# Gate projections of a merge moved into the attention stages, branch chunks packed in pairs, transposes and row maxima in other instructions

**Profile.** The page is one execution under the profiler, slowest core; times in us unless marked ns, Lnnn a source line. Parts: engine busy times, 40 slices in busy tenths (PEclk is TensorE's granted clock), DMA queues, the critical chain, the costliest instruction groups (busy, mean ns, idle before and its releaser), DMA issues.

```text
span 1935.3 us, 38995 instructions
## 1 busy us (share of the span) xinstructions
PE 1872.0 (97%) x14078; PEld 1755.2 (91%) x14078; DVE 1375.9 (71%) x2408; ACT 871.7 (45%) x1310; POOL 19.4 (1%) x40
## 2 busy tenths in 40 slices
PE   9999999999999999989889999999999999999998
PEld 8999999988999999978789999999999988887886
DVE  5677887865787844347666659996777778886565
ACT  4343434354434345364344445454444434444554
POOL 0000000010000000000000000000000000000000
PEclk9999999999999999889989999999999999999999
DMA  5546564423455525310046534555554545555554
GB/s 200 185 131 188 176 189 132 162 87 124 159 188 180 176 89 183 120 55 1 1 147 201 175 120 163 166 173 181 165 167 164 176 142 173 172 173 178 188 192 141
DMA packets 80420, 294.29 MB, mean 152 GB/s; under 512 B 8976, under 2 KB 9136, under 8 KB 79968
## 3 DMA queue, kind: packets, MB, share of 16 engines
q1 hardware_dynamic: 79632, 290.03, 45.9%
q0 software_dynamic: 720, 3.32, 0.5%
HBM read 292.26 MB, written 1.05 MB: 152 GB/s over the span
## 4 chain that ended last, share of the span: by engine, by line
PE 83%; DVE 13%; ACT 3%; issue 1%; DMA 0%; SPq 0%; DVEq 0%; ACTq 0%
PE ps L484 18%; PE ps L433 18%; PE ps L435 17%; PE ps L434 17%; DVE m L407 3%; PE ps L439 2%; PE ps L1571 2%; DVE m L1474 1%; PE ps L518 1%; DVE m L1470 1%; DVE m L582 1%; DVE m L1478 1%; PE ps L819 1%; ACT m L395 1%; PE ps L818 1%
## 5 line engine op out<-in xcount | busy, mean ns | idle before, releaser
L433 PE MATMUL ps<-m,m 128*128 128x256 f32 x3312 | 953.1, 288 | 29.6 <-DVE m L407 12.0
L434 PE MATMUL ps<-m,m 128*128 128x256 f32 x3312 | 942.4, 285 | 0.0
L435 PE MATMUL ps<-m,m 128*128 128x256 f32 x3312 | 942.3, 285 | 0.0
L407 DVE TENSOR_TENSOR m<-m,m 128x1024 fp32r<-128x1024 f32 x546 | 663.1, 1222 | 371.9 <-ACT m L395 370.5
L395 ACT ACTIVATE m<-m 128x1024 fp32r<-128x1024 f32 x546 | 573.6, 1051 | 233.5 <-PE ps L435 231.7
L433 PEld LDWEIGHTS ps<-m,m 128*128 128x128 f32 x3312 | 640.5, 193 | 38.8 <-issue 21.4
L434 PEld LDWEIGHTS ps<-m,m 128*128 128x128 f32 x3312 | 640.6, 193 | 0.6 <-issue 0.2
L435 PEld LDWEIGHTS ps<-m,m 128*128 128x128 f32 x3312 | 640.0, 193 | 0.0
L484 PE MATMUL ps<-m,m 128*128 128x512 f32 x1536 | 360.1, 394 | 2.0 <-DVE m L1669 2.0
L484 PEld LDWEIGHTS ps<-m,m 128*128 128x128 f32 x1536 | 287.1, 189 | 61.8 <-issue 2.1
L1630 ACT ACTIVATE m<-m 128x256 fp32r (+1 forms) x128 | 53.4, 418 | 204.0 <-PE ps L484 196.1
(11 more groups left out here) (225 smaller groups left out, 1222.5 us busy)
## 6 DMA issues: line engine op xcount, KB each, us to landing
m<-stream SPq DMA_DIRECT2D x546, 512.0 KB, 3.3
m<-alibi_t POOLq DMA_DIRECT2D x1, 1536.0 KB, 10.5
m<-con SPq DMA_DIRECT2D x1, 1417.0 KB, 10.6
m<-xT SPq DMA_DIRECT2D x1, 1024.0 KB, 4.9
y<-m SPq DMA_DIRECT2D x4, 256.0 KB, 2.6
m<-wcmpk POOLq DMA_DIRECT2D x1, 512.0 KB, 5.2
m<-wcmpv POOLq DMA_DIRECT2D x1, 512.0 KB, 5.6
m<-fin POOLq DMA_DIRECT2D x1, 512.0 KB, 5.3
```

Of the source, the lines that this page charges most:

```text
L407: nc.vector.tensor_tensor(w_lo[:, r, :], raw[:, r, :], w_hi[:, r, :].bitcast(F32), ALU.subtract)\
L433: nc.tensor.matmul(out, lhs[0], rhs[0], start=start, stop=False, **kw)
L434: nc.tensor.matmul(out, lhs[0], rhs[1], start=False, stop=False, **kw)
L435: return nc.tensor.matmul(out, lhs[1], rhs[0], start=False, stop=stop, **kw)
```

**Starting point.**

| what | value |
| --- | --- |
| time, median of 3 | 1934.39 us |
| the profiled execution's own time | 1937.23 us |
| its span in the profile | 1935.3 us |
| TensorE matmuls (PE) | 1872.0 us busy, 97% |
| VectorE (DVE) | 1375.9 us, 71% |
| ScalarE (ACT) | 871.7 us, 45% |
| chain that ended last | PE 83%, DVE 13%, ACT 3%, issue 1% |
| high halves (line 395), 546 | 1051 ns each |
| low halves (line 407), 546 | 1222 ns each |
| merge stage | from about 980 to 1098 us |

**Reference program.**

```python
def hybrid_mixer(h, ...):
    proj = h @ w_in
    ...
    o_sb = stick_breaking_attention(...)          # 8 heads
    o_nsa = nsa_attention(...)                    # 8 heads, compressed + selected + window keys
    o_hg = hgrn2_recurrence(qh, log(f), 1.0 - f, i)
    o_hg = rms_norm(o_hg, hgrn_norm) * silu(hg_g)
    gm = jax.nn.sigmoid(merge_g).reshape(B, T, 3, D_MODEL)   # merge_g: 3072 columns of proj
    m = gm[:, :, 0] * (o_sb @ w_sb) + gm[:, :, 1] * (o_nsa @ w_nsa) + gm[:, :, 2] * (o_hg @ w_hg)
    return m @ w_out
```

**Patch.** The 24 gate chunks come ahead of all branch chunks in the stream. Eight are multiplied inside the stick-breaking stage, four beside the nsa heads (a quarter of a chunk for each head), twelve in the recurrence and around it, in place of filler. ScalarE copies each raw gate out of PSUM (`gate_act`), and three sigmoids follow later. The branch chunks hold two feature tiles of one branch each: 12 full ones, where there were 8 and 8 half-filled. `transposed` uses the transpose instruction with the identity; the attention scores are added and reduced in one instruction for each of two column ranges, with signs turned. Around the norms, ScalarE's square root comes ahead of a chunk split, VectorE splits two chunks before the norm and one behind it, and low halves of `h` are made between its tiles.

```diff
     def transposed(out, v, unit):
-        return nc.tensor.matmul(out, v, unit, start=True, stop=True)
+        return nc.tensor.transpose(out, v, unit)
...
     def norm_act(act, n, source, base, hb=None, counts="part", first_chunks=0, last=None):
+        act.wait_ge(sum_ready, n + 1)
+        nc.scalar.activation(norm_t[:, :], ps[:, 7, 0:T], ACT.Sqrt, bias=eps[:, 0:1], scale=1.0 / D).then_inc(rms_ready, 1)
         if last is not None:
             walk_act(act, Step(last - 1), 1, 0)
-        act.wait_ge(sum_ready, n + 1)
-        nc.scalar.activation(norm_t[:, :], ps[:, 7, 0:T], ACT.Sqrt, bias=eps[:, 0:1], scale=1.0 / D).then_inc(rms_ready, 1)
...
     def norm_dve(dve, dc, n, weight, hb=None):
         for k in range(KD):
...
+            if hb is not None and k % 2 and k >= 3:
+                low((k - 3) // 2)
...
     def soft_dve(...):
-            nc.vector.scalar_tensor_tensor(a_s[:, p, :], ps[:, 4 + p, 0:SC3], SCALE, bias(st), ALU.mult, ALU.add).then_inc(s_read, 1)
-            dve.wait_ge(s_read, st.lin(1, base + 1))
-            nc.vector.tensor_reduce(a_max[:, p, 0:1], a_s[:, p, 0:P], AX.X, ALU.max, negate=True)
-            nc.vector.tensor_reduce(a_max[:, p, 1:2], a_s[:, p, P:SC3], AX.X, ALU.max,
-                                    negate=True).then_inc(max_ready, 1)
+            for c, (lo, hi) in enumerate(((0, P), (P, SC3))):
+                ins = nc.vector.tensor_tensor_reduce(a_s[:, p, lo:hi], ps[:, 4 + p, lo:hi], bias(st)[:, lo:hi], -SCALE,
+                                                     3e38, ALU.add, ALU.min, a_max[:, p, c:c + 1])
+            ins.then_inc(s_read, 1)
...
+    def gate_pe(pe, g, lo=0, hi=KD):
+
+        if lo == 0 and g >= 2:
+            pe.wait_ge(gate_raw, g - 1)
+        r = arrived(pe, Step(g), 1, CH["gm"])
+        for k in range(lo, hi):
+            ins = exact(ps[:, gate_bank(g), 0:T], wt(r, k), (h_hi[:, k, :], h_lo[:, k, :]), k == 0, k == KD - 1)
+        if hi == KD:
+            ins.then_inc(chunk_done, 1)
+
+    def gate_act(act, g):
+
+        act.wait_ge(chunk_done, CH["gm"] + g + 1)
+        nc.scalar.activation(gate_tile(g), ps[:, gate_bank(g), 0:T], ACT.Copy).then_inc(gate_raw, 1)
+        split_hi(act, Step(g), 1, CH["gm"] + RING)
+
+    def gate_dve(dve, g):
+        walk_dve(dve, Step(g), 1, CH["gm"])
...
     def stick_pe(pe, base, n, q, k, v):
         for j in range(n):
             scores(j)
-        keep_clock_pe(10, 2)
+            if j % 2:
+                gate_pe(pe, j // 2)
+        gate_pe(pe, 4)
         for j in range(n):
             sums_behind(j)
-        keep_clock_pe(4, 2)
+            if j % 4 == 3:
+                gate_pe(pe, 5 + j // 4)
         for j in range(n):
             values(j)
+            if j == 3:
+                gate_pe(pe, 7)
...
+    def gates_beside_pe(pe, s):
+        gate_pe(pe, 8 + s // 4, s % 4 * 2, s % 4 * 2 + 2)
...
     def hg_pe(pe):
...
-            if lv >= 1:
-                keep_clock_pe(3, 7)
+            gate_pe(pe, 14 + lv, 0, KD // 2)
...
             ins.then_inc(lv_scored, 1)
+            gate_pe(pe, 14 + lv, KD // 2, KD)
...
     def merge_pe(pe):
+        for e, (i, m) in enumerate(BR):
+            if i == 3:
+                pe.wait_ge(z_ready, ZB["merge"] + m + 1)
+                down(pe, arrived(pe, Step(e), 1, CH["br"]), ez[m % 2], m == 0, m == KD - 1)
+                continue
...
+            r = arrived(pe, Step(e), 1, CH["br"])
+            up(pe, r, ps[:, branch_bank(e), 0:T], 0, 4, (oT_hi, oT_lo), 4 * i, inc=False)
+            up(pe, r, ps[:, branch_bank(e), T:2 * T], 4, 4, (oT_hi, oT_lo), 4 * i)
```

More of the change, by code:

```diff
@@ L122, in chunk_plan @@
     for name, n in [("sc", 4 * KD), ("ffn0", 3 * NF), ("qkv", 24), ("wo", KD), ("ffn1", 3 * NF),
-                    ("p_split", 16), ("p_tok", 6), ("p_feat", 16), ("merge", 6 * KD),
+                    ("p_split", 16), ("p_tok", 6), ("p_feat", 16), ("gm", 3 * KD), ("br", 20),
                     ("pq", KD), ("peer", 2 * NKEY)]:
@@ L135 @@
 GSCALE = 2.0 ** 14
+BR = ((0, 0), (1, 0), (0, 1), (1, 1), (2, 0), (2, 1), (0, 2), (3, 0), (1, 2), (3, 1), (2, 2), (0, 3), (3, 2), (1, 3),
+      (3, 3), (2, 3), (3, 4), (3, 5), (3, 6), (3, 7))
+BRANCHES = [e for e, (i, _) in enumerate(BR) if i < 3]
 def build(nc, stream, xT, par, con, alibi_t, wg, wcmpk, wcmpv, peT, subk, fin2, y):
@@ L247, in build @@
     alibi = s_.take(8, SC3)
+    h_lf = s_.take(4, T)
+    O_BLK = s_.at
     blk_k, blk_v = s_.take(16, 2, CMP), s_.take(16, 2, 32)
-    h_lf = s_.take(4, T)
-    hq, hf, hi, hg = (hfeat[:, 4 * i:4 * i + 4, :] for i in range(4))
+    sg0, sg12 = at(O_BLK, KD, T), at(A0, 2 * KD, T)
+    part = at(O_ATT + 4 * T, 2, T)
+    hq, hf, hg, hi = (hfeat[:, 4 * i:4 * i + 4, :] for i in range(4))
     g_ = Area(SCR)
@@ L255, in build @@
     h_tmp = at(O_ATT + 16 * P, 4, T)
-    g2_ = Area(A0, O_ATT - 2 * D)
+    g2_ = Area(A0 + 2 * KD * T, O_ATT - 2 * D)
     lv_q, lv_k = g2_.take(2, 4 * P), g2_.take(2, 4 * P)
@@ L362, in build @@
     HB = {"moba": 0, "sb": 16, "nsa": 24, "end": 40}
-    MB = {b: b - 8 * (b > HB["sb"]) for b in HB.values()}
     TB = {HB["moba"]: 0, HB["nsa"]: 16}
@@ L580, in norm_dve, with low @@
             dve.wait_ge(h_part, hb)
+        def low(k):
+            dve.wait_ge(hi_part, hb + k + 1)
+            nc.vector.tensor_tensor(h_lo[:, 2 * k:2 * k + 2, :], h_f[:, 2 * k:2 * k + 2, :],
+                                    h_hi[:, 2 * k:2 * k + 2, :].bitcast(F32), ALU.subtract).then_inc(h_part, 1)
         for k in range(KD):
@@ L587, in norm_dve, with split_z @@
             return
[L588 to L591, removed]
+        low(3)
         dve.wait_ge(h_part, hb + 4)
-    def split_z(dve, dc, st, name, per, n, late=None):
+    def split_z(dve, dc, st, name, per, n, last=False):
         dve.wait_ge(z_full, st.lin(1, ZB[name] + 1))
@@ L603, in split_z @@
         nc.vector.tensor_tensor(z_lo, z_f, z_hi.bitcast(F32), ALU.subtract).then_inc(z_ready, 1)
-        if late is not None:
-            walk_dve(dve, st, *late)
-        if st.s >= 1:
+        if st.s >= 1 and not last:
             walk_dve(dve, st, a, b)
@@ L642, in one @@
             nc.vector.tensor_tensor(z_f, silu_o, conv_u, ALU.mult).then_inc(z_full, 1)
-            split_z(dve, dc, st, name, 3, n, late=(a, b) if last else None)
+            split_z(dve, dc, st, name, 3, n, last)
         steps(dve, dc, 0, n - 2, 2, one, first=2, per=5)
@@ L675, in one @@
             nc.vector.tensor_tensor(z_f, conv_g, bank(par, 0), ALU.mult).then_inc(z_full, 1)
-            split_z(dve, dc, st, "sc", 4, KD, late=(a, b) if last else None)
+            split_z(dve, dc, st, "sc", 4, KD, last)
         steps(dve, dc, 0, KD - 1, 6, one)
@@ L841, in head_stages_pe, with heads_pe @@
         return scores, turn, values
-    def heads_pe(pe, base, n, k, v, q=None):
+    def heads_pe(pe, base, n, k, v, q=None, beside=None):
         scores, turn, values = head_stages_pe(pe, base, k, v, q)
@@ L849, in one @@
                 scores(st)
-            if st.s in (1, 2):
-                keep_clock_pe(2, 2)
+            if beside is not None and st.s < n:
+                beside(pe, st.s)
             if 2 <= st.s <= n + 1:
@@ L865, in copy_weights, with soft_act @@
         nc.scalar.activation(a_t[:, st.mod(2), :], ps[:, 6 + st.mod(2), 0:SC3], ACT.Copy).then_inc(et_copied, 1)
-    def soft_act(act, base, n, loop=True):
+    def soft_act(act, base, n, loop=True, beside=None):
         def one(st):
@@ L870, in one @@
             if st.s < n:
-                act.wait_ge(max_ready, st.lin(1, MB[base] + 1))
+                act.wait_ge(s_read, st.lin(1, base + 1))
                 if TB[base] + st.s >= 2:
@@ L880, in one @@
                 copy_weights(act, base, prev(st, 2))
+            if beside is not None:
+                beside(act, st.s)
         steps(act, None, 0, n, 2, one, first=2 if loop else n)
@@ L884, in soft_act, with soft_dve @@
         one(Step(n + 1))
-    def soft_dve(dve, dc, base, n, bias, out, loop=True):
+    def soft_dve(dve, dc, base, n, bias, out, loop=True, beside=None):
         def score(st):
@@ L910, in one @@
                 rows(prev(st, 3))
+            if beside is not None:
+                beside(dve, st.s)
         steps(dve, dc, 0, n, 2, one, first=4 if loop else n, per=1)
@@ L914, in soft_dve, with gate_tile, gate_bank @@
             one(Step(j))
+    def gate_tile(g):
+        return sg0[:, g, :] if g < KD else sg12[:, g - KD, :]
+    def gate_bank(g):
+        return (2 if g < 14 else 6) + g % 2
+    def gate_pe(pe, g, lo=0, hi=KD):
[12 more added lines that the diff above has]
+        walk_dve(dve, Step(g), 1, CH["gm"])
     def stick_pe(pe, base, n, q, k, v):
@@ L945, in stick_pe, with clock_beside_pe, gates_beside_act, gates_beside_dve @@
             scores(j)
-        keep_clock_pe(10, 2)
+            if j % 2:
+                gate_pe(pe, j // 2)
+        gate_pe(pe, 4)
         for j in range(n):
             sums_behind(j)
-        keep_clock_pe(4, 2)
```

(211 more changed lines are left out.)

14 lines of the change are left out of this document (4 added, 10 removed).

**Effect.** New time over old: 0.9769, so faster.

The kernel takes 1890.06 us (median of 4, 1887.13 to 1891.64) where the kernel before took 1934.35 us in the same comparison: ratio 0.9769, 95% interval 0.9752 to 0.9786, so 44 us faster. The profiled execution is the fastest of the four and spans 1885.3 us, 50.0 less than the 1935.3 of before.

The account below looks back on a forecast made before the run. The prediction took TensorE to bound the merge and moba heads. Merge and attention together 39 us, moba heads 6, turns elsewhere 3 and norms 18 sum to 66 us saved, giving 1868 us, between 1842 and 1896.

Parts of the forecast that it names:

- the norms: At five norms, two low halves and a high half leave the chain, with an earlier low half of h: 18 us.
- the moba heads: Moba heads: as many turns as the nsa heads and bound by TensorE too, so about 6 us gained.
- turns elsewhere: Turns outside the attention stages and moba heads: 3 us gained.
- The merge loses 64 us and attention grows by 25: Merge: 576 gate matmuls leave, 64 us; attention: grows about 20 plus 5 for late gate chunks; together about 39 us gained.
- cheaper turns: Attention stages: the transpose instruction saves an estimated 10 us of the 27.0 us that turns take as plain float32 matmuls.
- Turns as transposes: Turns by transpose instruction: 10 us in the attention stages, about 6 in the moba heads, 3 elsewhere.
- The rival that gate chunks would stall the attention chains by 55 us on top of 20: Attention stages: every gate chunk's splits stall in series, 55 us on the 20; turns no cheaper, another 16; 1950 us; slower 0.04.

**Why the prediction came true in its direction and fell short in its size.**

The main cause is that the gate projections moved out of a stage that TensorE bounds into stages where it had idle and filler time. Put alone into the kernel before, with the packed branch chunks, this move gave 24 us (1911.13 against 1935.07); left out of the change, it cost 25.6 (1915.67 against 1890.06). That is more than half of the 44 us. All the rest alone, the transposes, the shorter maximum and the new order around the norms, gave 19.7 (1915.67 against 1935.39), so the two parts add up to 43.7. Alone, the move shortens the end of the recurrence and the merge by 69.8 us (140.3 to 70.5) and lengthens the three attention stages by 42.1. In an FFN of this kernel 63 chunks of 24 matmuls, those behind the first three, take 183.3 us, so a chunk costs 2.91 us. By the matmul counts 23 of the 24 gate chunks went into the three attention stages and one stayed in the last stage. The 23 are 66.9 us of work; as the stages grew by 42.1, some 25 us fell into time that was idle or filled before. It covers least beside the nsa heads, where TensorE was already busy: four chunks, 11.6 us of work, cost 9.6. It covers most in the levels of the recurrence, where eleven chunks, 32.0 us, cost 18.6; the eight in the stick-breaking stage, 23.3 us, cost 13.9.

Three things stay open. No run has the moved gates without the packed branch chunks; the last stage lost 2.9 us more than the 66.9 of the moved work, and how much of the gain is the packing's is not shown. The granted clock of the stick-breaking stage rose with the gates from 0.84 to 1.00, which by the means is at most 5 us (an estimate: 0.16 of its 31.8 us), so part of what was covered there may be clock and not idle time. And the change also unrolls VectorE's loop over the moba heads; no run parts this from the shorter maximum.

The forecast was 1868 us, between 1842 and 1896; 1890 lies in the range, 22 above the forecast. By the stages of the two traces most of this lies at the norms: the mixer gave 35.5 us of 39, the moba heads and the turn-out behind them 6.8 where 6 were forecast, projections and compression 2.7 where 3 were forecast for turns elsewhere, and the norms nothing of 18. The terms of the forecast:

- The merge loses 64 us and attention grows by 25: net 39, or 29 without the 10 that it put to cheaper turns. The mixer's four stages fell from 258.8 to 223.3 us with everything, 35.5, and by 27.7 with the gates alone. This step held in its net, and partly by luck, as two misses cancel. With the gates alone the last stage lost 69.8 us and not 64: the forecast had put all 1056 matmuls of the merge into the 118 us from 980 us on, but 73 of them run before and 24 behind. And the attention stages grew by 42.1 us, where the forecast without cheaper turns makes 35.
- Turns as transposes: 10 in the attention stages, 6 in moba and 3 elsewhere, 19 in all. Undoing them alone cost 14 us (1904.34). The direction was right and the size a third too high. In the mixer they gave 10.3 us (233.6 to 223.3), 4.8 of it in the nsa stage, beside the gate chunks. In the moba heads the 5.3 us came out near the 6 by luck: transposes with the old maximum made that stage 7 us longer (48.2), the shorter maximum with plain turns 1.5 us shorter (39.7), and only the two together gave 35.9.
- The norms: 18 us, because two low halves (2.27 us) and one high half (1.04 us) of chunks stood in the chain there. This is the step that failed: the new order alone gave 1.2 us of 1935, with an interval that includes none. The rows did leave the chain, but at each of them another path ended hardly earlier. The two low halves stood ahead of the residual; TensorE's sum of squares, which needs the residual, stands in TensorE's queue behind the merge's last matmul. In the kernel before the sum started 0.4 us behind that matmul's modelled end, at 1102.24 us, and with the new order alone 0.2 us ahead of it: 0.6 of the 2.27 us came back. The high half ran ahead of the square root, but beside TensorE's sum of squares, on which the square root waits anyway. The sum took 3.72 us, and the square root started at 1106.23, 0.3 behind its end; in the kernel after it starts at once. And VectorE's work from the reciprocal on (reciprocal, eight tiles, four low halves) is one queue of 7.5 us in either order: the last low half ended 7.45 us behind the reciprocal's start before and 7.64 after, as these lines of VectorE's timeline show, of the kernel before:

```profile
1106.74 1.75 DVE L577 RECIPROCAL m<-m 128x256 f32<-128x256 f32 x1 [0.56 <-ACT m L567]
...
1111.70 2.49 DVE L590 TENSOR_TENSOR m<-m,m 128x512 fp32r<-128x512 f32 x4
```

and of the kernel after:

```profile
1055.17 2.48 DVE L561 TENSOR_TENSOR m<-m,ps 128x512 f32<-128x512 f32 x4 [4.90 <-PE ps L441]
...
1060.84 1.75 DVE L583 RECIPROCAL m<-m 128x256 f32<-128x256 f32 x1 [0.92 <-ACT m L571]
...
1067.01 1.47 DVE L590 TENSOR_TENSOR m<-m,m 128x512 fp32r<-128x512 f32 x2
```

  The first matmul starts earlier, but the first chunk of 24 still ends behind the last low half. With the new order alone the norm behind the merge took 18.3 us, 1.1 less than before, where 4 were forecast. In the change it even became longer than before (20.0 against 19.4): the new merge code waits for the whole last chunk ahead of the residual, which is the idle time of 4.90 us until TensorE's line 441; the old code added each part of the sums as it came, and its residual began at 1100.84 us, before the last matmul had ended. The double norm ahead of the mixer's projections took 36.0 us against 33.9, at a mean granted clock of 0.86 against 0.90, and used up what the other norms gained.

- The one-instruction maximum had no term of its own. Undoing it alone cost 14 us, nearly all in moba, and 9.7 of these came back with filler matmuls. Turns and maximum are no separate terms: undone together, with the norms' order, they cost 21 us (1911.13), and either alone 14. With short turns and the old maximum TensorE waited 0.54 us for a copy that stands behind VectorE's reductions, just before its clock fell.

The rival that gate chunks would stall the attention chains by 55 us on top of 20 did not occur: with the gates alone these stages grew by 42.1 us in all, less than the 66.9 us of matmuls that they took in. The 1950 us that went with it leave out the norms' 18: with them the forecast's own terms make about 1934, no change.

**What to carry to other kernels.**

Work that bounds one stage is best moved to where its engine idles or turns filler, and the gain is read from how much of it fits there: 25 us of 66.9 here. A row in a chain of waits is worth its length only if nothing else ends at the same moment, so look for the next-latest path (a sum on another engine, the same engine's queue) before it enters a sum. When one engine's step is shortened, check what it then waits for, and what its clock does in the gap.

**What the hardware did that was not expected.**

A cheaper instruction made a stage slower. With transposes in place of plain turns but the old three-instruction maximum, TensorE's records left 1.5 us free in the first 21.6 us of the moba stage, and its granted clock then fell from 2.4 to 1.2 GHz for the remaining 26.6 us; the stage took 48.2 us, against 41.2 with plain turns before the change. One plain filler matmul of 128 columns for each head behind the first three held the clock at full in this stage and brought the stage to 39.6 us and the kernel from 1904.27 to 1894.55. In the change itself, with transposes and the shorter maximum, it stayed at full without this filler, in 35.9 us.

The Trainium skill, in "TensorE: Matmul & The Clock Gate", Part 4: PE-mode transpose, says that a transpose does not count as busy time for the clock in the way that a matmul does. The run with the fallen clock agrees with it, but gaps and transposes came together there, so that no run here parts the two. Under "Terms" the same page of the Trainium skill has transpose mode as four times faster for float32. The measurement is less, and it decides for this kernel: in the chain of the moba heads a turn of three tiles went from 0.86 to 0.48 us, which is 1.8 times.
